# Moving one of two elementwise steps of the gated embedding from VectorE to GpSimd

### Which function is being tuned?

```python
def trunk_layer(x, p, conv_buf, pool_buf, start, w):
    h = rmsnorm(x, w['g_ffn1'])
    x = x + 0.5 * swiglu(h, w['w_ffn1_up'], w['w_ffn1_down'])
...
    x = x + merged @ w['w_o']
    h = rmsnorm(x, w['g_ffn2'])
    x = x + 0.5 * swiglu(h, w['w_ffn2_up'], w['w_ffn2_down'])
    h = rmsnorm(x, w['g_ple'])
    x = x + jax.nn.sigmoid(h @ w['w_ple_gate']) * (p @ w['w_ple_proj'])
    return x, v_a, new_conv, new_pool
```

### What does the change do?

The wait for the product and the sum onto x leave VectorE's program; GpSimd's program gets a branch for the embedding's items that waits for the product and makes the same sum, and ticks the same semaphore. Buffers, waits of others and the order of steps are as before.

```diff
@@ vector_program
                     w.wait_ge(*done("psig", *k))
                     b = bank_of("pp", *k)
                     e.tensor_tensor(out=tb[:, :n], in0=tmpA[tmpA_at[("psig",) + k][0]][:, :n], in1=b[:, :n], op=ALU.mult).then_inc(*tick("pmul", *k))
-                    w.wait_ge(*done("pmul", *k))
-                    e.tensor_tensor(out=xT[:, d, cs], in0=xT[:, d, cs], in1=tb[:, :n], op=ALU.add).then_inc(*tick("padd", *k))
@@ gpsimd_program
+                elif kind == "ple":
+                    t, l, d, g = k
+                    c0, n, cs = cols(t, g)
+                    tb = tmpB[tmpB_at[("pmul",) + k][0]]
+                    w.wait_ge(*done("pmul", *k))
+                    e.tensor_tensor(out=xT[:, d, cs], in0=xT[:, d, cs], in1=tb[:, :n], op=ALU.add).then_inc(*tick("padd", *k))
```

### What did one profiled run look like?

One profiled execution on the slowest core, in us unless ns is written; L12 is line 12 of the kernel. 1 busy time (PEld: TensorE's weight loads), 2 busy tenths in 40 slices (PEclk: granted clock), 3 DMA queues, 4 the chain that ended last, 5 costly groups with the idle time before them and its releaser, 6 DMA issues.

```text
span 3159.8 us, 49134 instructions; the slowest of 8 cores (3153.0 to 3159.8 us)
## 1 busy us (share of the span) xinstructions
PE 3082.6 (98%) x17008; PEld 1672.4 (53%) x17151; DVE 1280.5 (41%) x2350; ACT 926.8 (29%) x1736; POOL 464.6 (15%) x906
## 2 busy tenths in 40 slices
PE   7999999999999999999999999999999999999997
PEld 2444444444444444444566556666656665666664
DVE  2225644226214644214522664522362257553226
ACT  3114323115112523113511342311151135232115
POOL 2111111111111111111111111111111111111110
PEclk9999999999999999999999999999999999999999
DMA  9455456544454545546574443544335434445431
GB/s 176 72 82 73 61 77 91 78 70 74 76 77 75 81 61 87 81 71 116 127 142 73 77 74 61 88 74 68 62 59 86 74 62 73 68 71 85 67 64 57
DMA packets 143116, 252.18 MB, mean 80 GB/s; under 512 B 19104, under 2 KB 33696, under 8 KB 142880
## 3 DMA queue, kind: packets, MB, share of 16 engines
q0 software_dynamic: 125392, 222.68, 46.0%
q1 hardware_dynamic: 17488, 26.35, 2.8%
HBM read 461.50 MB, written 10.10 MB: 149 GB/s over the span
## 4 chain that ended last, share of the span: by engine, by line
PE 91%; DVE 3%; ACT 2%; issue 2%; DMA 1%; DVEq 0%; POOL 0%; ACTq 0%; SPq 0%; POOLq 0%
PE bank L624 89%; DVE sb_hT L941 1%; PE bank L668 1%; DMA sb_xT<-xT 1%; DVE sb_tmpB L1125 1%; ACT L882 0%; DMA sb_unit<-w_ffn_up 0%; DVE sb_xT L941 0%; ACT L803 0%; DVE sb_xT L1127 0%; PE bank L711 0%; ACT sb_rstd L807 0%; PE bank L721 0%; DVE sb_tmpB L1021 0%; DVE sb_tmpB L1016 0%
## 5 line engine op out<-in xcount | busy, mean ns | idle before, releaser
L624 PE MATMUL bank<-sb_hT,sb_unit 128*128 128x512 bf16 (+2 forms) x11110 | 2073.0, 343 | 16.0 <-DVE sb_hT L941 6.4
L624 PEld LDWEIGHTS bank<-sb_hT,sb_unit 128*128 128x128 bf16 x11200 | 1094.7, 98 | 923.1 <-issue 37.5
L624 PE MATMUL bank<-sb_R,sb_unit 128*128 128x512 bf16 (+2 forms) x5078 | 964.1, 341 | 2.2
L624 PEld LDWEIGHTS bank<-sb_R,sb_unit 128*128 128x128 bf16 x5120 | 499.9, 98 | 412.4 <-issue 0.7
L955 DVE TENSOR_TENSOR sb_R<-sb_tmpA,bank 128x512 bf16<-128x512 f32 (+2 forms) x440 | 261.2, 594 | 952.2 <-PE bank L624 910.7
L813 ACT ACTIVATE sb_tmpA<-bank 128x512 f32<-128x512 f32 (+2 forms) x440 | 229.8, 522 | 964.1 <-PE bank L624 949.7
L1159 POOL DMA_DIRECT2D sb_unit<-w_ffn_up x352 | 186.8, 546 | 1023.5 <-PE bank L624 1000.5
L878 ACT ACTIVATE sb_tmpA<-bank 128x512 f32<-128x512 f32 (+2 forms) x240 | 125.3, 522 | 381.1 <-PE bank L624 337.2
L962 DVE SCALAR_TENSOR_TENSOR sb_xT<-bank,sb_xT 128x320 f32<-128x320 f32 (+2 forms) x160 | 95.5, 597 | 295.1 <-PE bank L624 295.1
L941 DVE SCALAR_TENSOR_TENSOR sb_hT<-sb_xT,sb_vec_sb,sb_rstd 128x512 bf16<-128x512 f32 (+2 forms) x296 | 177.6, 657 | 77.8 <-ACT sb_rstd L809 77.8
L797 ACT ACTIVATE sb_tmpA<-sb_xT 128x384 f32<-128x384 f32 (+2 forms) x140 | 77.5, 553 | 439.5 <-DVE sb_xT L962 439.5
(11 more groups left out here) (127 smaller groups left out, 1188.3 us busy)
## 6 DMA issues: line engine op xcount, KB each, us to landing
sb_unit<-w_ffn_up POOLq DMA_DIRECT2D x352, 256.0 KB, 6.2
sb_unit<-w_in POOLq DMA_DIRECT2D x176, 256.0 KB, 6.8
sb_unit<-w_ffn_down POOLq DMA_DIRECT2D x128, 256.0 KB, 5.0
sb_unit<-w_ffn_down POOLq DMA_DIRECT2D x64, 192.0 KB, 4.2
sb_unit<-w_o POOLq DMA_DIRECT2D x32, 256.0 KB, 9.4
sb_unit<-w_ple_gate POOLq DMA_DIRECT2D x32, 256.0 KB, 6.0
sb_R<-xT SPq DMA_DIRECT2D x8, 544.0 KB, 18.0
sb_xT<-xT SPq DMA_DIRECT2D x8, 544.0 KB, 23.1
```

Source lines behind the costliest of these rows:

```text
L624: last = e.matmul(out, lt, rh, start=(i == 0), stop=(i == len(pairs) - 1))
```

### How long did it take before?

| what | before |
|---|---|
| median of 3 runs | 3529.86 us |
| lowest, highest of them | 3162.9, 3747.59 us |
| the profiled execution: time | 3161.37 us |
| its span on the slowest core | 3159.8 us |
| TensorE busy in the span | 98% |
| VectorE busy | 41% |
| ScalarE busy | 29% |
| GpSimd busy | 15% |
| chain of waits, TensorE's share | 91% |
| chain of waits, VectorE's share | 3% |

### Did it help?

New time over old: 1.0037, so close to no change.

| what | before | after |
|---|---|---|
| median of 4 runs of each | 3162.2 us | 3173.4 us |
| the profiled execution: time | 3161.37 us | 3174.16 us |
| its span on the slowest core | 3159.8 us | 3172.6 us |
| VectorE busy | 1280.5 us | 1258.0 us |
| GpSimd busy | 464.6 us | 559.8 us |

The ratio is 1.0037 with the 95% interval [1.0024, 1.0049]: the kernel became slower by 11.2 us by the medians, about 12 us by the ratio. In about half of the executions of either kernel one die ran at a lower clock and some per cent longer; those are left out of every number here, which is why the medians of all runs lie higher.

The account below looks back on a forecast made before the run. The prediction took TensorE to set the end, with VectorE behind only in embedding items that also make the next norm's applies. From 3161.4 us it summed - 3 - 2 + 2 to 3158 us, range 3147 to 3172 us.

Parts of the forecast that it names:

- Within 2%: For the whole kernel's time: a change of no more than 2% either way, given a chance of 0.95.
- An apply-bound item falls on VectorE to about 2.0 us: Embedding items beside the next norm's applies: from 2.72 us, TensorE becomes the limit; 0.3 us each, about 20 items, say 3 us.
- The length of the addition: GpSimd's embedding additions: 1.28 us at 512 columns, 0.96 us at 384, 0.80 us at 320, fitting into an item.
- The two buffers between the product and the addition: The embedding's two tmpB buffers: they come free in time, since GpSimd's addition fits into an item.
- the way to slower that I had named: GpSimd additions beside VectorE take 2.5 us or more, full buffers pace 80 items, 0.8 us more each: 3225 us; slower chance 0.03.
- 2 us in all: Cost in the embedding: last addition 0.3 us longer, one more handover per item into the squares, weight loads issued after an addition.
- Four items lose 0.5 us each: At the end, where the program waits for VectorE, four items get 0.5 us shorter each, a gain of 2 us.

### Why was the prediction wrong?

**What was measured, and the cause.** The step that makes the embedding's sum on x moved from VectorE to GpSimd. The kernel took 3173.4 us against 3162.2 before, a ratio of 1.0037 [1.0024, 1.0049]; I had forecast 3158 us, a small gain, within 3147 to 3172 us. Within 2% was right, the sign and the range were not. The main cause is that the addition on GpSimd and the applies on VectorE (the instructions that scale x by the norm's result), which come side by side in many embedding items, shut each other out: the second apply of a pair, 0.74 us alone, takes 1.75 us when it meets an addition, and 27 applies grew by 22.9 us together. With the applies reading one of their inputs from PSUM, and all 80 additions still on GpSimd, the changed kernel (which then leaves out the norms' values) took 3162.7 us, 2.4 us above the kernel before with the same edit, in place of 11 us.

**The step that failed: "An apply-bound item falls on VectorE to about 2.0 us".** That step subtracted the 0.69 us addition from the 2.72 us that an item (one channel block, one group of columns, two applies) takes on VectorE, and took the rest as unchanged. The item rose to 2.94 us. It fell to 1.91 us, as the step had it, once the applies read from PSUM. So the relief was there, but more than all of it went into waiting. By the starts of ScalarE's instructions in the traces, taking the exclusion away gave back 8.8 us in three of the four stretches of the embedding: 10.0 us were lost in them with the applies from SBUF, 1.2 us with them from PSUM. The other stretch, whose applies were left reading SBUF in that run, lost 3.2 us in it, against 2.9 us without the edit.

**What the trace of before showed, and what it did not.** GpSimd made only four elementwise instructions there, and none met an apply. But one sign stood in it: a copy of two columns on VectorE, 0.16 us at fourteen places, took 0.68 us both times that it met one of them, and ended 0.03 us after it. In the trace of before:

```profile
1853.86 1.26 POOL L1171 TENSOR_TENSOR sb_vg_s<-sb_vg_s,sb_lng 64x512 f32<-64x512 f32 x1 [14.73 <-ACT sb_vg_s L842]
...
1854.47 0.68 DVE L1031 COPY sb_hist_c<-sb_cinp 128x2 f32<-128x2 f32 x1
```

The trace did show, too, that the apply, unlike the product, reads two tensors from SBUF; the product, with one input in PSUM, was never stretched (0.68 us after as before). The Trainium skill states the rule on its page "SBUF — State Buffer". Section "Who interferes with whom" has it that a VectorE instruction with two inputs in SBUF contends with a GpSimd instruction that reads SBUF, and that one with at most one SBUF input, outside VectorE's two-port modes, does not. Section "SBUF: two separate sides" adds that whichever starts first has the shared ports for its whole length and the other blocks fully. The traces agree on who contends: with one input in PSUM neither was longer than alone. They agree in the main on the rest: the addition that began under the first apply took 1.64 in place of 1.27 us, and the second apply ended after the addition. But it ended only 0.55 us after, less than its own 0.74 us, so by the records it was not held up for its whole length; why, no run shows.

**The length of the addition** was taken as 1.28 us for 512 columns, and 0.96 and 0.80 us for 384 and 320. Alone it took 1.27, 0.99 and 0.86 us: right. The two buffers between the product and the addition did come free in time for most items (VectorE waited for one 8 times, 10.9 us in all), and the way to slower that I had named, 80 items paced by full buffers (3225 us), did not come. The page "GPSIMD Engine Reference" of the Trainium skill, section "4.1 Engine selection", gives GpSimd about twice VectorE's time for an elementwise operation with two inputs; here it was 1.27 to 0.69 us, so 1.8 times.

**"2 us in all" for the longer addition, the handover and the loads** was the term with too small a size. With GpSimd adding only in the 31 items that have no apply beside them, where no apply is shut out and five additions left on VectorE are, by 1.8 us together, the kernel took 3168.5 us, and the traces put 6.2 us on the embedding stretches. One place is seen in the trace: at the start of a group ScalarE's first square, and the table load behind it, come later, 0.62 us at the first and 3.6 us in all over eight of the ten starts. Moving the weight loads behind the last item changed nothing that the times can tell (3173.7 us).

**"Four items lose 0.5 us each" at the end**, a gain of 2 us, was about right in size for a kernel without the exclusion: with the applies from PSUM in both kernels, the changed one gained 1.7 us in the last stretch. As made, the kernel lost 1.7 us in it.

What stays open: how much of the 6.2 us is the delay at the group starts and how much TensorE's lower clock behind it, and how much relief the first three stretches could have given, since no run took away both the exclusion and the longer addition while keeping the whole sum.

### What carries over to other kernels?

Before work goes from VectorE to GpSimd, list what VectorE will run in the same moments: with an fp32 instruction there that reads two tensors from SBUF the two engines took turns here, 1.75 us in place of 0.74, and moving 0.69 us of work made the item longer. Look for it in the trace that you have: an instruction that is longer only where GpSimd computes, as a copy of 0.16 us was here, at 0.68 us. Where the partner on VectorE had one input in PSUM, the same GpSimd work ran beside it and neither grew. And look at the first item of each group: an addition that takes 0.6 us longer delays whatever ScalarE has queued behind it, even where the steady items hide it.

### What did the runs show of the hardware that was not expected?

- The exclusion shows in the record as length, not as a wait: the second apply starts on time, 749.90 us in the chain, and simply lasts 1.75 us. No wait of the apply names GpSimd.
- Behind five loads in GpSimd's order an apply was shut out before the addition's own record began: the pair of applies from 775.66 us should have ended at 777.07 us, the addition is recorded from 777.21 us, and the pair ended at 779.09 us, again about 0.55 us after the addition. The five loads alone did not stretch the applies in the kernel before (1.41 us for the pair beside them). The Trainium skill's page "Perfetto Trace Analysis", section "GPSIMD Engine Instruction", advises to take a GpSimd span in a profile as unreliable; that start agrees with it, but no run here shows when the addition really began.
- An addition of 8 columns took 0.20 us alone and 0.58 us beside a pair of applies; the pair kept its 1.41 us.
